# Gated embedding: eleven blocks of the product begun in the stage in front, and gates taken by rotation work in place of every fourth operation

### Which function is being tuned?

```python
# end of the first layer
y = jnp.einsum('bse,ed->bsd', jnp.concatenate([ya, yb], axis=-1), w_out[i])
x = x + y
gate = jax.nn.sigmoid(jnp.einsum('bsd,de->bse', x, w_ple_gate[i]))
x = x + gate * jnp.einsum('bsp,pd->bsd', p[i], w_ple_proj[i])
...
# state-space mixer of the next layer: a_re + i a_im is a magnitude and a rotation
a_re = mag * jnp.cos(li * dt)
a_im = mag * jnp.sin(li * dt)
...
_, _, h_re, h_im = lax.associative_scan(
    _complex_linear_combine, (a_re_t, a_im_t, bu_re, bu_im), axis=1)
```

### What does the change do?

TensorE makes the first 7 of 8 blocks of the gate product of tile 0 and the first 4 of tile 1 (11 blocks, 33 matmuls) after the last transposes of the stage in front, and leaves them out in the stage itself. VectorE no longer takes a gate after every fourth rotation operation: each operation adds its elements a partition plus 128 to a count, and a gate is taken when the count has reached the next multiple of 1,280.

```diff
+GATE_BEGUN = [[(0, 0, k) for k in range(KT - 1)], [(2, 0, k) for k in range(4)]]
 ...
 # stage_mixer_product, tensor
+            def begin_gate(u):
+
+                for bank, k0, k in GATE_BEGUN[u]:
+                    src = pt if bank % 2 else xt
+                    mm3(nc, chip.ps[:, bank, 0:CH], src.at(slice(None), k, slice(u * P, u * P + P)),
+                        then.bufs[0].at(slice(None), k0 + k, slice(None)), k == 0, False)
 ...
             turn(NT - 1)
+            pe.wait_ge(then.split, 1)
+            for u in range(2):
+                begin_gate(u)
 ...
 # rotations
-    def link(ins):
+    def link(ins, size=PAIRS):
 
         ticks[0] += 1
         ins.then_inc(s_rot, 1)
-        between()
+        between(size)
         dve.wait_ge(s_rot, ticks[0])
 
     def tt(out, a, b, op):
-        link(nc.vector.tensor_tensor(out, a, b, op))
+        link(nc.vector.tensor_tensor(out, a, b, op), int(np.prod(out.shape[1:])))
 ...
 # stage_gated_embedding, tensor
                         for k in range(kn):
+                            if u < 2 and (bank, k0, k) in GATE_BEGUN[u]:
+                                continue
 ...
 # stage_gated_embedding, vector
-            def between():
-                calls[0] += 1
-                if calls[0] % 4 == 0 and tiles[0] < chunks * NT:
+            def between(size):
+
+                calls[0] += size + PAIRS * 4
+                if calls[0] >= (tiles[0] + 1) * 1280 and tiles[0] < chunks * NT:
                     gated()
```

### What did one profiled run look like?

The page is one execution under the profiler, slowest core; times in us unless marked ns, Lnnn a source line. Parts: engine busy times, 40 slices in busy tenths (PEclk is TensorE's granted clock), DMA queues, the critical chain, the costliest instruction groups (busy, mean ns, idle before and its releaser), DMA issues.

```text
span 3176.0 us, 48765 instructions
## 1 busy us (share of the span) xinstructions
PE 3099.0 (98%) x17764; PEld 2630.6 (83%) x17764; DVE 2023.3 (64%) x3766; ACT 1061.9 (33%) x2057; POOL 1415.8 (45%) x1207
## 2 busy tenths in 40 slices
PE   8999999989999999999999999999999999999998
PEld 7787878778987889888888888988889788888886
DVE  4667676655799212777777775555553777777766
ACT  3545454531124210422222222543431422222221
POOL 6534343316544234665555535311114755555533
PEclk9999999999999999999999999999999999999999
DMA  6211111053212112011111111000002011111111
GB/s 198 73 59 43 62 43 63 14 190 87 77 28 58 54 53 91 30 48 46 53 53 49 44 53 63 11 18 18 17 21 94 27 53 53 53 53 53 53 53 53
DMA packets 181816, 179.39 MB, mean 56 GB/s; under 512 B 50234, under 2 KB 163066, under 8 KB 181498
## 3 DMA queue, kind: packets, MB, share of 16 engines
q1 hardware_dynamic: 181566, 177.02, 17.5%
q10 hardware_dynamic: 96, 0.26, 0.0%
HBM read 160.12 MB, written 22.38 MB: 57 GB/s over the span
## 4 chain that ended last, share of the span: by engine, by line
PE 63%; DVE 2%; issue 1%; ACT 1%; POOL 0%; POOLq 0%; DVEq 0%; ACTq 0%
PE banks L2755 17%; PE banks L79 14%; PE banks L81 14%; PE banks L80 14%; PE banks L3572 2%; PE banks L3549 1%; PE banks L215 1%; PE banks L3506 0%; PE banks L3507 0%; PE banks L3488 0%; POOL x L183 0%; PE banks L3515 0%; PE banks L2377 0%; POOL rstd L178 0%; DVE stats L168 0%
## 5 line engine op out<-in xcount | busy, mean ns | idle before, releaser
L2992 DVE TENSOR_TENSOR x<-x,banks 128x512 f32<-128x512 f32 x784 | 523.2, 687 | 241.2 <-PE banks L2755 232.7
L79 PE MATMUL banks<-winhi,xt_hi 128*128 128x512 f32 (+1 forms) x576 | 225.3, 391 | 10.4 <-ACT vz L984 3.8
L81 PE MATMUL banks<-winhi,xt_lo 128*128 128x512 f32 (+1 forms) x576 | 212.6, 369 | 0.0
L80 PE MATMUL banks<-winlo,xt_hi 128*128 128x512 f32 (+1 forms) x576 | 212.3, 369 | 0.0
L79 PE MATMUL banks<-h1t_hi,f1w_buf_hi 128*128 128x512 f32 x512 | 199.5, 390 | 1.6 <-issue 1.6
L79 PE MATMUL banks<-h3t_hi,f2w_buf_hi 128*128 128x512 f32 x512 | 199.5, 390 | 1.6 <-issue 1.6
L81 PE MATMUL banks<-h3t_hi,f2w_buf_lo 128*128 128x512 f32 x512 | 199.2, 389 | 0.0
L81 PE MATMUL banks<-h1t_hi,f1w_buf_lo 128*128 128x512 f32 x512 | 199.2, 389 | 0.0
L80 PE MATMUL banks<-h1t_lo,f1w_buf_hi 128*128 128x512 f32 x512 | 199.2, 389 | 0.0
L80 PE MATMUL banks<-h3t_lo,f2w_buf_hi 128*128 128x512 f32 x512 | 199.2, 389 | 0.0
L632 POOL TENSOR_TENSOR mixsmall<-mixsmall,neghalf 128x4 f32<-128x4 f32 x64 | 67.4, 1053 | 194.0 <-DVE mixsmall L1144 193.9
(11 more groups left out here) (551 smaller groups left out, 9337.1 us busy)
## 6 DMA issues: line engine op xcount, KB each, us to landing
f1w_raw<-in_w_ff SPq DMA_DIRECT2D x32, 1024.0 KB, 5.1
f2w_raw<-in_w_ff SPq DMA_DIRECT2D x32, 1024.0 KB, 5.2
winraw<-in_w_in SPq DMA_DIRECT2D x128, 128.0 KB, 2.4
gluw_raw<-in_ssm_w_glu SPq DMA_DIRECT2D x14, 512.0 KB, 4.5
x<-in_x SPq DMA_DIRECT2D x8, 512.0 KB, 6.3
wow_raw<-in_w_out SPq DMA_DIRECT2D x4, 1024.0 KB, 5.9
x<-in_x SPq DMA_DIRECT2D x1, 4096.0 KB, 14.2
gew_raw<-in_w_ple_gate SPq DMA_DIRECT2D x4, 1024.0 KB, 5.1
```

The source lines that it names most:

```text
L79: nc.tensor.matmul(out, a.hi, b.hi, start=start, stop=False)
L80: nc.tensor.matmul(out, a.hi, b.lo, start=False, stop=False)
L81: return nc.tensor.matmul(out, a.lo, b.hi, start=False, stop=stop)
L2992: nc.vector.tensor_tensor(xx, xx, chip.ps[:, 4 + 2 * (p % 2) + g, :], ALU.add).then_inc(s_acc, 1)
```

### What were the times without the change?

| what | value |
|---|---|
| median of 3 runs | 3176.18 us (3175.23 to 3179.05) |
| the profiled execution's own time | 3177.8 us |
| span of its profile | 3176.0 us |
| TensorE matmul busy | 3099.0 us (98%) |
| VectorE busy | 2023.3 us (64%) |
| GpSimd busy | 1415.8 us (45%) |
| ScalarE busy | 1061.9 us (33%) |

### What happened to the run time?

New time over old: 1.0019, so close to no change.

The changed kernel takes 3182.18 us (median of 22 runs, 3178.04 to 3186.82) against 3176.28 us for the kernel before in the same sessions (22 runs, 3173.31 to 3180.24): 5.9 us more, ratio 1.0019, 95% interval 1.0013 to 1.0025. It is slower, by a little under 0.2%. The ratios in this document are of the means of the runs.

A forecast was written before the change was run, and what follows sets the result against it. TensorE was taken to bound the stage. Tile 9 about 8 us late, plus about 2 us of slow restart, less the 1 us wait saved and some of the new wait, gave 8 us more: 3184.2 us, range 3177 to 3188.

The forecast's parts named there:

- 33 matmuls fit into the idle time, worth some 6 us: TensorE at the stage boundary: 33 matmuls, about 4.0 us, fit into 4.72 us idle; off the slow start, some 6 us.
- The number of operations costs there, not their width: VectorE beside GpSimd: SBUF-only operations last as long as GpSimd's own, 5.50 us for a 256-wide add, 1.0 us per 32-wide.
- one long wait, for gate 5: TensorE at tile 9: gate 5 comes near 849, so the tile, begun near 841.5 before, starts about 8 us late.
- split the next weights: GpSimd splits the next chunk, 8.1 us, brought forward to 840.6 by the earlier tiles, while gate 5 lacks four operations.
- 24 rotation operations done 7 us after the start: VectorE, no longer waiting for its first gate, has 24 operations and two gates behind it by 814.
- One slow restart of 2 us: TensorE after the long wait at tile 9: a slow restart adds about 2 us.
- the slow start: TensorE's first tile of the stage: lasts until 812.7 in the kernel before, where a later tile takes 3.6 us.
- the one wait of before: TensorE in the kernel before: the 1 us it loses to a wait is saved.
- the early blocks give some 4 us of the loss back: Side remark with the count-alone run: the early begin gives some 4 us back in the changed kernel.

### Why was the prediction right, and where it was off?

**The main cause.** The change is slower because it takes the early gates after seven or eight narrow rotation operations and no longer after four, in a stretch in which GpSimd makes each of them some five times as long, and TensorE may start a tile only when the gate four tiles back is done. Four variants of the stage show it: 118.5 us before, 119.4 us with the blocks begun early alone, 124.8 us with the new count alone, 125.5 us with both. In run times: 3177.1, 3177.1, 3184.4, and 3182.2 us, the last in other sessions, in which the kernel before took 3176.3 us. The count costs 6 us of the stage with or without the early blocks. That the cause is the meeting with GpSimd, and not the count as such, is shown by narrowing 15 GpSimd operations on the mixer's inputs in that stretch, which leaves most of these inputs unmade: the changed kernel then runs in 3170.3 us, with no wait of TensorE for a gate, while the kernel before stays at 3177.4 us with the same narrowing.

**The forecast total, 3184.2 us, was near, in part by luck:** 3182.2 us was measured, 5.9 us more than before where 8 us more was forecast. With a ratio of 1.0019 it falls just inside the band "within 0.2%", which had a chance of 0.34, and not in "slower", the favourite with 0.58; the interval, 1.0013 to 1.0025, reaches into both.

**"33 matmuls fit into the idle time, worth some 6 us": right.** They fit (0.57 us of idle time is left), and where nothing else holds TensorE, with GpSimd's work narrowed in both kernels, the changed stage is 5.98 us shorter.

**"The number of operations costs there, not their width": right.** In the changed kernel 32-wide operations take about 1 us each while GpSimd works on the mixer inputs, 64-wide ones 1.2 us and the 256-wide add 0.89 us; alone a 32-wide one takes 0.2 us. Two 32-wide ones took 5.75 us beside the second weight split. The product of the gate, which has one input in PSUM, took 0.41 us in the same stretch. The Trainium skill, page "SBUF — State Buffer", section "Who interferes with whom", says that a VectorE instruction with two SBUF inputs contends with a GpSimd instruction that reads SBUF, and that one with at most one SBUF input (outside modes that use both ports) does not; section "SBUF: two separate sides" says that whichever of the two starts first has the shared ports for the whole instruction. By that rule the gates' products pass and the rotations stand; the trace agrees for VectorE's operations, with 0.41 us for the products and about 1 us for the rotations.

**Where it was off: the forecast had one long wait, for gate 5.** It let gate 5 come near 849 us, so that tile 9 starts about 8 us late. It let GpSimd split the next weights, 8.1 us of work that holds up VectorE, as soon as its mixer inputs were done, just before gate 5. But that split waits for a load that is issued when TensorE has done tile 7, and tile 7 was itself late: gate 3 came 24.5 us after the start of the stage, where the forecast had 21. The forecast had 24 rotation operations done 7 us after the start; GpSimd's first weight split, which began 5.9 us after the start and not 7.5 us as before, caught VectorE before that, and the 24th was done only 15 us after the start. Later GpSimd stood idle 4.47 us for its next load, in which VectorE got gates 4 and 5 through; the split fell on gate 6. So there were three waits, of 3.46, 2.22 and 3.46 us, for gates 3, 4 and 6.

**The errors partly cancelled.** Tile 8 could start at 832 us by the forecast, so tile 9 some 3.6 us later, and a gate at 849 us makes a wait of some 13 us; 9.14 us of waits were measured. One slow restart of 2 us was forecast; the changed stage lost 5.16 us at the low clock, in stretches after each of the three waits. The gains were as forecast: 4.0 us of matmuls, the slow start (2 us forecast, 2.3 us measured) and the one wait of before, 1 us. Together the waits and the restarts, less these gains, make 7.0 us of the stage, against the 8 us of the forecast. The wait was sized some 4 us too long and the low clock some 3 us too short.

**A belief that went with the experiments also fell:** that the early blocks give some 4 us of the loss back. No such gain shows. Where VectorE's gates set the pace, TensorE only arrives earlier at the next wait: with the count, the stage is 125.5 us with them and 124.8 us without; with gates after every fourth operation, 119.4 and 118.5 us.

### What carries over to other kernels?

Before work is moved ahead on the bounding engine, find what will stop it next. Here TensorE may run four tiles ahead of VectorE's gates: with the blocks begun early and the gates left after every fourth operation, the 6 us gained at the start went, 36 us later, into one wait of 5.30 us and its slow restart. Weights for interleaving two chains on VectorE should follow what an operation costs where it runs: beside GpSimd's operations of 1.06 us one with two SBUF inputs took about 1 us whether it was 32 elements wide (1.06 us) or 256 (0.89 us), so a rule that counts elements starves the chain that TensorE waits for. And a short wait of TensorE should be priced with its restart: in the changed kernel the three waits of 9.14 us brought 5.16 us more at the low clock, where the same stage without a wait, with GpSimd's work narrowed, lost less than 0.1 us to it.

### What did the runs show of the hardware that was not expected?

The windows view of the changed kernel behind its first wait, cut where the matmuls become slow, and of the kernel with the count alone behind its first wait:

```profile
829.28:829.75 0.47, 0.47 (x3) 0.47 (x4) 0.47 (x1) 0.00 (x0) 0.47 (x1) 0.96 0.00 0
829.75:832.96 3.21, 3.21 (x18) 3.21 (x17) 3.14 (x4) 0.38 (x1) 3.07 (x4) 0.50 0.00 0
...
832.48:836.30 3.82, 3.82 (x30) 3.66 (x30) 3.75 (x4) 0.39 (x1) 3.74 (x4) 1.00 0.00 0
```

After a wait of 3.46 us TensorE began again with matmuls of full speed (0.39 us for the first) and the clock fell only then, to 0.50 for 3.2 us; after the second, of 2.22 us, it began at the low clock (0.55 us for the first matmul), and the granted clock was 0.51 in the 3.2 us that followed. So a wait can be paid for while the engine is already running again: tile 7, between the two waits, took 5.3 us instead of 3.6 us. Nor does the length of a wait alone tell its price: in the kernel with the count alone a wait of 2.24 us was followed by a whole tile at full clock. Nor did GpSimd lose much by the contention: its multiplications for the mixer inputs mostly stayed at 1.06 us, with one at 1.24 us, while VectorE's 32-wide operations took about five times as long as alone.
